# Key selection in another order: shortest block first beside the recurrence, twelve rounds of the longest block in the mixers' end

## The chip, the cores and the metric

The kernel runs on one core of a Trainium2 chip. Its metric is the device time of one execution in microseconds (us), here as the median of several runs. Work is spread by hand over five engines that run on their own and meet at semaphores: PE (TensorE, the matmuls), DVE (VectorE), ACT (ScalarE), POOL (GpSimd) and SP (SyncE, which issues the DMAs). Each engine works through its own instructions strictly in the order in which the program lists them.

## The reference

Two model blocks run one after the other on 512 tokens of width 1024. The second has two layers, and each layer has three mixers side by side: a recurrence (RWKV), a sparse attention (DSA) and a retention. The change concerns the choice of keys in the sparse attention. For every query, an index score is computed against all visible keys, the 128 best keys are kept, and attention runs over these alone:

```python
topk = min(B_TOPK_MAX, n_keys // 4)        # 128 of 512
def one_block(args):                       # 128 queries
    ...
    score = jnp.where(visible[None], score, -jnp.inf)
    _, idx = lax.top_k(score, topk)
    valid = idx <= q_pos[None, :, None]
    c_sel = jax.vmap(lambda cb, ib: cb[ib])(c, idx)
    logits = jnp.einsum('bqhc,bqkc->bqhk', q_lat_b, c_sel)
    logits = jnp.where(valid[:, :, None, :], logits, -jnp.inf)
    prob = jax.nn.softmax(logits, axis=-1)
    o_lat = jnp.einsum('bqhk,bqkc->bqhc', prob, c_sel)
```

The recurrence, whose work lies beside the selection, is computed in chunks of 64 steps, by products of 64x64 matrices:

```python
def step(S, inp):
    r_t, w_t, k_t, v_t, a_t, b_t = inp
    sa = jnp.einsum('bhvk,bhk->bhv', S, a_t)
    S = S * w_t[:, :, None, :] + sa[..., None] * b_t[:, :, None, :] + v_t[..., None] * k_t[:, :, None, :]
    return S, jnp.einsum('bhvk,bhk->bhv', S, r_t)
```

## The kernel before, in words

The second block is a row of stages with a barrier of all engines behind each: a chain of dense layers, then for each layer three mixer stages, `rwkv_prepare_stage`, `rwkv_recurrence_stage` and `mixers_end_stage`, and again a chain. No scheduler decides the order: each engine's instructions are written out by hand in each stage.

**Selection.** The queries are in four blocks of 128. Block 0 sees at most 128 keys and needs no choice; blocks 1, 2 and 3 have score tiles of 256, 384 and 512 columns. The class `Select` (from L2140) finds the 128 best keys of a row in 16 rounds of 8: `max` (L2158) takes the eight largest scores, `match_replace` (L2160) overwrites them by a mark. Behind a block's sixteenth round one `tensor_scalar` (L2164) turns the marked scores into an additive mask, which is what the attention later adds to its logits. The two instructions of a round wait for each other by semaphores ("found", "marked"), and all run on DVE. There are 48 rounds in each layer: block 3 first, then 2, then 1. A method `rounds(dve, count)` writes the next `count` of them.

**Recurrence.** DVE's program in `rwkv_recurrence_stage` calls `select.rounds` between its own steps, so that the rounds lie in gaps where DVE would wait for PE. Four token tiles go through in two pairs ("lanes"): (0, 1), then (2, 3). In each pair DVE masks PE's products (L2770), adds the terms z1 to z5 of a matrix inverse one after the other (L2774; the term is added for both tiles of the pair, and PE's next product waits for it), and finishes the transition matrices (L2830, L2834). The rounds stand as 3 ahead of the first pair, then 2, 2, 2, 2, 2, 2, 2, 3 behind the steps of each pair, and 5 between the pairs. Those behind z1, z2 and z3 are what lies ahead of the additions of z2, z3 and z4; those behind MRK, the third mask, are ahead of z1. A loop over the seven chunk boundaries (q = 1 to 7) follows: PE makes the next state (L2661), DVE adds a term (L2843), PE uses it at once for the state after; DVE also adds each chunk's output (L2845) and has one round at the end of each pass.

**Mixers' end.** DVE first normalises the recurrence's output (L3184, L3200), then works through a stream of 40 score tiles that PE makes: 16 of retention and 24 of attention (6 heads in each of 4 blocks). Index 0 to 5 are retention, then attention and retention alternate. `evict(i)` (L3146 for attention, L3154 for retention) takes tile i out of PSUM, `negate(i)` (L3161) makes the softmax shift. For the attention tile u DVE then divides by the sum (L3213, L3217, from which PE's transpose of u starts) and copies out the finished head u - 2 (L3166). ACT does the exponential in between. Three PSUM banks hold score tiles, so PE may be at most three tiles ahead of DVE's evictions:

```python
for i in range(4, R0 + 1):        # R0 = 6
    evict(i)
    negate(i)
for i, (kind, u) in enumerate(stream):
    ...
    if i + 1 < N:
        evict(i + 1)
```

Here i = 4 and 5 are retention tiles and i = 6 is the first attention tile. Heads u = 0 to 5 belong to block 0, u = 18 to 23 to block 3.

Of the kernel before, what the change touches and what calls it, by code (L numbers as in the profile page):

```python
# [44 lines left out]
class Span:  # L45


    def __init__(self, tokens):
        self.tokens = tokens
        self.banks = -(-tokens // 512)  # L50
        self.width = tokens // self.banks
# [2079 lines left out]
TOPK = 128  # L2131
# [8 lines left out]
class Select:  # L2140
# [1 line left out]


    SIGNALS = ("found", "marked", "keys_ready")
    BLOCKS, ROUNDS = (3, 2, 1), TOPK // 8

    def __init__(self, nc, m, s):
        self.nc, self.w, self.s, self.n = nc, Dsa(m), s, 0

    def rounds(self, dve, count):  # L2150
        for _ in range(count):
            i, r = self.n // self.ROUNDS, self.n % self.ROUNDS
            if i == len(self.BLOCKS):
                return
            score = self.w.score[self.BLOCKS[i]]
            if self.n:
                dve.wait_ge(self.s["marked"], self.n)
            self.nc.vector.max(self.w.top, score).then_inc(self.s["found"], 1)  # L2158
            dve.wait_ge(self.s["found"], self.n + 1)
            self.nc.vector.match_replace(score, self.w.top, score, TAKEN).then_inc(self.s["marked"], 1)  # L2160
            self.n += 1
            if r == self.ROUNDS - 1:
                dve.wait_ge(self.s["marked"], self.n)
                self.nc.vector.tensor_scalar(score, score, 0.5 * (HIDDEN + TAKEN), NEG, ALU.is_gt, ALU.mult).then_inc(  # L2164
                    self.s["keys_ready"], 1)

# [283 lines left out]
def rwkv_recurrence_stage(nc, m, layer):  # L2450
# [34 lines left out]
    with stage(nc, f"rwkv_rec{layer}", "v_turned", "b_turned", "k_turned", "a_turned", "tok_v", "tok_b", "tok_k", "tok_a",  # L2485
# [278 lines left out]

        @block.vector
        def _(dve):
            select = Select(nc, m, s)

            def masked(dst, src, mask):
                return nc.vector.tensor_tensor(by_parity(dst), by_bank(src), spread2(mask), ALU.mult)  # L2770
# [68 lines left out]
            for q in range(1, CHUNKS):  # L2839
                t, now = q // 2, slice(64 * q, 64 * q + 64)  # L2840
                if q + 1 < CHUNKS:
                    dve.wait_ge(s["s_made"], q)
                    nc.vector.tensor_tensor(state(q + 1), s_bank(q), of_chunk(w.N, q), ALU.add).then_inc(s["s_out"], 1)  # L2843
                dve.wait_ge(s["ys_made"], q)
                nc.vector.tensor_tensor(w.v[:, :, now], w.v[:, :, now], ys_bank(q), ALU.add).then_inc(s["ys_out"], 1)  # L2845
                select.rounds(dve, 1)
            select.rounds(dve, 3 * Select.ROUNDS)


class Late:  # L2850
# [23 lines left out]
def mixers_end_stage(nc, m, layer, d):  # L2874
# [9 lines left out]
    C, H, NB, NK = 3, 6, SEQ // QB, SEQ // P  # L2884
# [21 lines left out]
    with stage(nc, f"mixers_end{layer}", "w_loaded", "const_loaded", "mean_psum", "centred", "f_squared", "f_sums", "f_root",  # L2906
# [1 line left out]
               "c_psum", "tok_ready", "q_psum", "q_out", "scored", "evicted",  # L2908
               "shift_ready", "exp_done", "own", "prob_ready", "probT_psum", "probT_ready", "out_psum", "out_ready",
               "weighed", "y_ready", "y_squared", "y_sums", "y_root", "y_factor", "y_spread", "y_normed", "final_psum",  # L2910
               "done") as (block, s):
        @block.sync
        def _(sp):
            sp.dma_start(e.both, d["dsa_w"][layer]).then_inc(s["w_loaded"], 16)
# [219 lines left out]
        @block.vector  # L3134
        def _(dve):
            own = Own(dve, s["own"])

            def evict(i):
                kind, u = stream[i]
                dve.wait_ge(s["scored"], i + 1)  # L3140
                if kind == "dsa":
                    b, h = dsa[u]
                    n = (b + 1) * QB
                    if u >= LB:
                        dve.wait_ge(s["probT_psum"], u - LB + 1)
                    nc.vector.tensor_tensor_reduce(out=e.logits[u % LB][:, 0:n], in0=m.ps[:, bank(i), 0:n], in1=keys[b],  # L3146
# [16 lines left out]
            def keep(u):  # L3163
                b, h = dsa[u]
                dve.wait_ge(s["out_psum"], u + 1)
                nc.vector.tensor_copy(e.olat[:, h, b * QB:(b + 1) * QB], m.ps[:, 4 + u % 2, 0:QB]).then_inc(s["out_ready"], 1)  # L3166
# [34 lines left out]
            for i in range(4, R0 + 1):  # L3201
                evict(i)
                negate(i)
            for i, (kind, u) in enumerate(stream):
                if i < R0:
                    continue
# [10 lines left out]
                nc.vector.tensor_scalar(x, x, total[u % LB], None, ALU.mult).then_inc(s["prob_ready"], 1)  # L3217
                if u >= 2:
                    keep(u - 2)
                if u in RWKV_OUT:  # L3220
                    to_rwkv_out(RWKV_OUT.index(u))
                elif u == RET_SUMS:
# [186 lines left out]
```

## Time and profile before

| | before |
|---|---|
| median of 3 runs | 3841.46 us (3838.23 to 3842.89) |
| the profiled execution | 3844.25 us, span 3842.5 us |
| PE busy | 3641.4 us, 95% of the span |
| DVE busy | 2069.6 us, 54% |
| ACT busy | 1392.0 us, 36% |
| mean granted clock of TensorE | 0.969 of full |

A profile shows one execution. The span runs from the first instruction to the last; the execution's own time is 1.75 us longer, and 2.79 us above the median of the runs. The share of busy time is an average over many stages: a matmul counts as busy while others are queued behind it, and its end is modelled. What limits a stage is read from that stage alone, from what ended each engine's idle time. In a timeline row, the first number is the start in us from the span's start, the second how long the instruction (or the merged group of xcount) took; a bracket at the end holds the idle time of the engine before it and what released it. No bracket means that the engine went on without a pause.

### The profile page before, as it was taken

What the parts mean: (1) busy time and instruction counts of PE and PEld (TensorE: products, weight loads), DVE (VectorE), ACT (ScalarE), POOL (GpSimd) and SP (SyncE); (2) the same over time, 40 slices, a digit from 0 to 9 for tenths busy, and PEclk for the clock granted to TensorE, in tenths of its full rate; (3) what the DMA queues carried; (4) which work ended last, traced back from release to release, by engine and by line L of the source; (5) the groups of instructions that cost most, each with busy time, mean ns of one, the idle gap of its engine ahead of it and who ended that gap; (6) DMA issues with size and microseconds to landing.
All of it is one profiled execution on the core that took longest, in us unless ns stands there. A gap on an engine that the chain in (4) does not pass through costs nothing. (4 is left out here: it accounts for less than half of the span.)

```text
span 3842.5 us, 61888 instructions
## 1 busy us (share of the span) xinstructions
PE 3641.4 (95%) x26432; PEld 3156.0 (82%) x26432; DVE 2069.6 (54%) x3468; ACT 1392.0 (36%) x2229; POOL 83.0 (2%) x137
## 2 busy tenths in 40 slices
PE   8999999899999998999997889999999997889998
PEld 8999999788899997888866668888888865668886
DVE  6757653544476636443368554444443368665443
ACT  6634332544343324222233343223232233343321
POOL 0000000111000000000001000000000000000000
PEclk9999999999899998999988999999999997999999
DMA  4232232222222232333310023333333310013332
GB/s 142 72 94 77 89 92 85 73 67 74 77 65 90 90 93 75 99 93 105 99 32 3 17 83 99 96 93 102 99 92 97 107 48 2 18 57 97 99 94 77
DMA packets 86849, 303.75 MB, mean 79 GB/s; under 512 B 9632, under 2 KB 9760, under 8 KB 86320
## 3 DMA queue, kind: packets, MB, share of 16 engines
q1 hardware_dynamic: 86576, 299.80, 25.4%
q8 instruction: 209, 3.42, 0.4%
q14 instruction: 64, 0.52, 0.0%
HBM read 297.63 MB, written 2.13 MB: 78 GB/s over the span
## 5 line engine op out<-in xcount | busy, mean ns | idle before, releaser
L625 DVE TENSOR_TENSOR two_w_lo<-one_raw,two_w_hi 128x1024 fp32r<-128x1024 f32 (+1 forms) x336 | 403.1, 1200 | 797.5 <-ACT two_w_hi L617 794.5
L640 PE MATMUL psum<-two_x_hi,two_w_hi 128*128 128x512 f32 x1768 | 690.4, 391 | 1.1 <-DVE two_rows L1157 0.9
L640 PE MATMUL psum<-two_x_hi,two_w_lo 128*128 128x512 f32 x1768 | 687.9, 389 | 0.0
L640 PE MATMUL psum<-two_x_lo,two_w_hi 128*128 128x512 f32 x1768 | 687.9, 389 | 0.0
L617 ACT CAST two_w_hi<-one_raw 128x1024 fp32r<-128x1024 f32 (+1 forms) x336 | 344.3, 1026 | 836.8 <-PE psum L640 826.3
L1903 PE MATMUL psum<-one_x_hi,one_w_hi 128*128 128x264 f32 x1376 | 392.7, 285 | 7.4 <-DVE one_x_lo L725 7.1
L640 PEld LDWEIGHTS psum<-two_x_hi,two_w_hi 128*128 128x128 f32 x1768 | 331.9, 188 | 72.2 <-issue 1.4
L1903 PE MATMUL psum<-one_x_lo,one_w_hi 128*128 128x264 f32 x1376 | 390.6, 284 | 0.0
L1903 PE MATMUL psum<-one_x_hi,one_w_lo 128*128 128x264 f32 x1376 | 390.4, 284 | 0.0
L640 PEld LDWEIGHTS psum<-two_x_lo,two_w_hi 128*128 128x128 f32 x1768 | 331.9, 188 | 70.0 <-issue 1.4
L640 PEld LDWEIGHTS psum<-two_x_hi,two_w_lo 128*128 128x128 f32 x1768 | 331.8, 188 | 69.1
L640 PE MATMUL psum<-two_h_hi,two_w_hi 128*128 128x512 f32 x832 | 325.4, 391 | 15.4 <-DVE two_w_lo L625 15.4
L640 PE MATMUL psum<-two_h_hi,two_w_lo 128*128 128x512 f32 x832 | 324.6, 390 | 0.0
L640 PE MATMUL psum<-two_h_lo,two_w_hi 128*128 128x512 f32 x800 | 312.3, 390 | 0.0
L1903 PEld LDWEIGHTS psum<-one_x_hi,one_w_hi 128*128 128x128 f32 x1376 | 259.8, 189 | 9.9 <-DVE one_x_lo L725 9.3
L1903 PEld LDWEIGHTS psum<-one_x_lo,one_w_hi 128*128 128x128 f32 x1376 | 260.0, 189 | 0.0
L1903 PEld LDWEIGHTS psum<-one_x_hi,one_w_lo 128*128 128x128 f32 x1376 | 258.8, 188 | 0.0
L625 DVE TENSOR_TENSOR one_w_lo<-one_raw,one_w_hi 128x1024 fp32r<-128x1024 f32 (+2 forms) x148 | 173.6, 1176 | 132.9 <-ACT one_w_hi L617 131.1
L1903 PE MATMUL psum<-one_h_hi,one_w_hi 128*128 128x264 f32 x704 | 200.1, 284 | 2.4 <-ACT one_pads L2002 2.4
L1903 PE MATMUL psum<-one_h_lo,one_w_hi 128*128 128x264 f32 x704 | 200.4, 285 | 0.0
L1903 PE MATMUL psum<-one_h_hi,one_w_lo 128*128 128x264 f32 x704 | 199.7, 284 | 0.0
L640 PEld LDWEIGHTS psum<-two_h_hi,two_w_hi 128*128 128x128 f32 x832 | 156.9, 189 | 49.8 <-DVE two_w_lo L625 17.2
(486 smaller groups left out, 6709.4 us busy)
## 6 DMA issues: line engine op xcount, KB each, us to landing
one_raw<-in_swi_in SPq DMA_DIRECT2D x172, 512.0 KB, 3.6
one_raw<-in_ffn_in SPq DMA_DIRECT2D x88, 512.0 KB, 3.7
one_raw<-in_swi_out SPq DMA_DIRECT2D x64, 448.0 KB, 3.3
one_raw<-in_mix_in SPq DMA_DIRECT2D x54, 512.0 KB, 3.6
one_raw<-in_attn_w SPq DMA_DIRECT2D x32, 512.0 KB, 3.8
one_raw<-in_swi_out SPq DMA_DIRECT2D x32, 512.0 KB, 3.6
one_raw<-in_ffn_out SPq DMA_DIRECT2D x32, 448.0 KB, 3.4
one_raw<-in_lru_w SPq DMA_DIRECT2D x24, 512.0 KB, 3.7
```

The source lines that it names most:

```text
L617: self.nc.scalar.copy(self.place(u)[0], self.m.raw[:, u % self.RAW, 0:self.cols(u)]).then_inc(self.s["w_hi"], 1)
L625: self.nc.vector.tensor_tensor(lo, self.m.raw[:, u % self.RAW, 0:self.cols(u)], hi.bitcast(FP32), ALU.subtract).then_inc(self.s["w_lo"], 1)
L640: last = self.nc.tensor.matmul(self.m.ps[:, bank, :], a[:, w], b[:, k0 + k, :], start=(start and k == 0 and q == 0), stop=(stop and k == n ...
L1903: ins = nc.tensor.matmul(m.ps[:, bank + h, 0:HALF], a[:, w], b[:, k0 + k, cols[h]], start=(start and q == 0), stop=(stop and q == 2))
```

## The change

`Select` takes the blocks in the order 1, 2, 3 and is made for a range of rounds: the first 36 (blocks 1 and 2, and 4 rounds of block 3) are written in the recurrence, the other 12 of block 3 in the mixers' end. The loop over the chunks no longer has rounds. In the mixers' end 2 rounds stand behind each of the evictions 4, 5 and 6, and one behind the division of each of the heads u = 0 to 5. A wait for block 3's mask stands ahead of the evictions of that block.

```diff
-    BLOCKS, ROUNDS = (3, 2, 1), TOPK // 8
-
-    def __init__(self, nc, m, s):
-        self.nc, self.w, self.s, self.n = nc, Dsa(m), s, 0
+    BLOCKS, ROUNDS = (1, 2, 3), TOPK // 8
+    BESIDE_RECURRENCE = 36
+
+    def __init__(self, nc, m, s, first, end):
+        self.nc, self.w, self.s, self.n, self.first, self.end = nc, Dsa(m), s, first, first, end
...
-            if i == len(self.BLOCKS):
+            if self.n == self.end:
                 return
...
-            if self.n:
-                dve.wait_ge(self.s["marked"], self.n)
+            if self.n > self.first:
+                dve.wait_ge(self.s["marked"], self.n - self.first)
...
-            select = Select(nc, m, s)
+            select = Select(nc, m, s, 0, Select.BESIDE_RECURRENCE)
...
                 nc.vector.tensor_tensor(w.v[:, :, now], w.v[:, :, now], ys_bank(q), ALU.add).then_inc(s["ys_out"], 1)
-                select.rounds(dve, 1)
-            select.rounds(dve, 3 * Select.ROUNDS)
...
-               "done") as (block, s):
+               "done", *Select.SIGNALS) as (block, s):
...
+            select = Select(nc, m, s, Select.BESIDE_RECURRENCE, 3 * Select.ROUNDS)
...
                     n = (b + 1) * QB
+                    if b == NB - 1:
+                        dve.wait_ge(s["keys_ready"], 1)
...
             for i in range(4, R0 + 1):
                 evict(i)
                 negate(i)
+                select.rounds(dve, 2)
...
                 if u >= 2:
                     keep(u - 2)
+                select.rounds(dve, 1)
                 if u in RWKV_OUT:
```

How the rows of DVE's program move is shown at three places. In all of them `two_keys` holds the scores and masks, and a MAX is named by its eight results alone, so that a round's width is read from the MATCH_REPLACE under it.

The first is DVE in the recurrence's first pair, from the last of four decay products (L2780) over two rounds to the addition of z2. Before:

```order
L2780 TENSOR_TENSOR two_ring<-two_low,two_high 128x384
L2158 MAX two_keys<-two_keys 128x8
L2160 MATCH_REPLACE two_keys<-two_keys 128x512
L2158 MAX two_keys<-two_keys 128x8
L2160 MATCH_REPLACE two_keys<-two_keys 128x512
L2774 TENSOR_TENSOR two_work<-psum,two_work 128x384 x2
```

With the change:

```order
L2781 TENSOR_TENSOR two_ring<-two_low,two_high 128x384
L2159 MAX two_keys<-two_keys 128x8
L2161 MATCH_REPLACE two_keys<-two_keys 128x256
L2159 MAX two_keys<-two_keys 128x8
L2161 MATCH_REPLACE two_keys<-two_keys 128x256
L2775 TENSOR_TENSOR two_work<-psum,two_work 128x384 x2
```

The rows stand in the same places, and the rounds are half as wide (256 columns for 512). So are the two rounds ahead of z1 and the two ahead of z3. In the second pair it is the other way round: one of the two rounds ahead of its z2 is 512 wide where it was 256, and both ahead of its z3 are.

The second place is DVE where the loop over the chunks begins, from the second pair's last transition matrix (L2830). Before:

```order
L2830 TENSOR_TENSOR two_high<-psum,two_ring 128x384
L2834 TENSOR_TENSOR two_low<-two_low,psum 128x2x3x64
L2843 TENSOR_TENSOR two_misc<-psum,two_high 128x192
L2845 TENSOR_TENSOR two_low<-two_low,psum 128x3x64
L2158 MAX two_keys<-two_keys 128x8
L2160 MATCH_REPLACE two_keys<-two_keys 128x256
L2843 TENSOR_TENSOR two_misc<-psum,two_high 128x192
```

With the change:

```order
L2831 TENSOR_TENSOR two_high<-psum,two_ring 128x384
L2835 TENSOR_TENSOR two_low<-two_low,psum 128x2x3x64
L2844 TENSOR_TENSOR two_misc<-psum,two_high 128x192
L2846 TENSOR_TENSOR two_low<-two_low,psum 128x3x64
L2844 TENSOR_TENSOR two_misc<-psum,two_high 128x192
```

The rounds between a pass's two additions and the next pass are gone.

The third is DVE in the mixers' end, from the eviction of tile 6 (two ISA rows, with the shift behind them) over that of tile 7 and the first division to the next attention tile's eviction or, with the change, the round ahead of it. Before:

```order
L3146 ISA two_high,stat<-psum,causal 128x128
L3146 ISA stat 128x1
L3161 TENSOR_SCALAR stat<-stat 128x1
L3154 TENSOR_TENSOR two_ring<-psum,two_ring 128x128
L3213 RECIPROCAL stat<-stat 128x1
L3217 TENSOR_SCALAR two_high<-two_high,stat 128x128
L3146 ISA two_high,stat<-psum,causal 128x128
```

With the change:

```order
L3148 ISA two_high,stat<-psum,causal 128x128
L3148 ISA stat 128x1
L3163 TENSOR_SCALAR stat<-stat 128x1
L2159 MAX two_keys<-two_keys 128x8
L2161 MATCH_REPLACE two_keys<-two_keys 128x512
L2159 MAX two_keys<-two_keys 128x8
L2161 MATCH_REPLACE two_keys<-two_keys 128x512
L3156 TENSOR_TENSOR two_ring<-psum,two_ring 128x128
L3216 RECIPROCAL stat<-stat 128x1
L3220 TENSOR_SCALAR two_high<-two_high,stat 128x128
L2159 MAX two_keys<-two_keys 128x8
L2161 MATCH_REPLACE two_keys<-two_keys 128x512
```

Two rounds now stand behind the shift of tile 6, as they do behind the evictions of tiles 4 and 5, and one behind the division of each of the first six heads.

## Rows read from the trace of the kernel before

**Rows 1.** Windows (us; PE, PEld, DVE, ACT, POOL busy (instructions); clock, DMA, GB/s), both layers

```profile
2043.00:2149.00 106.00, 85.46 (x2892) 81.38 (x2892) 87.82 (x216) 35.27 (x76) 15.24 (x16) 0.93 0.02 4
2173.60:2205.50 31.90, 27.72 (x119) 14.67 (x119) 23.52 (x95) 10.65 (x39) 0.00 (x0) 1.00 0.00 1
3351.10:3383.00 31.90, 27.73 (x118) 14.68 (x119) 23.48 (x95) 10.69 (x39) 0.00 (x0) 1.00 0.00 1
```

**Rows 2.** Timeline of DVE (start us, us, instruction, idle before): rounds and a rewrite

```profile
2046.21 0.68 DVE L2158 MAX8 two_keys<-two_keys 128x8 f32<-128x512 f32 x1
2047.72 0.69 DVE L2158 MAX8 two_keys<-two_keys 128x8 f32<-128x512 f32 x1
...
2081.71 0.43 DVE L2164 TENSOR_SCALAR two_keys<-two_keys 128x512 f32<-128x512 f32 x1
...
2119.59 0.42 DVE L2158 MAX8 two_keys<-two_keys 128x8 f32<-128x256 f32 x1
2120.56 0.43 DVE L2158 MAX8 two_keys<-two_keys 128x8 f32<-128x256 f32 x1
```

**Rows 3.** Timeline of PE: its waits for DVE in the recurrence

```profile
2065.40 0.91 PE L2518 MATMUL psum<-two_work,two_ring 64*64 64x64 f32 x24 [1.01 <-DVE two_work L2774]
...
2071.20 1.61 PE L2518 MATMUL psum<-two_work,two_wide 64*64 64x64 f32 x48 [2.09 <-DVE two_work L2774]
...
2075.03 0.92 PE L2532 MATMUL psum<-identity,two_work 64*64 64x64 f32 x24 [2.22 <-DVE two_work L2774]
...
2113.18 0.92 PE L2518 MATMUL psum<-two_work,two_ring 64*64 64x64 f32 x24 [0.90 <-DVE two_work L2774]
...
2119.35 0.91 PE L2532 MATMUL psum<-identity,two_work 64*64 64x64 f32 x24 [1.05 <-DVE two_work L2774]
```

**Rows 4.** Timeline of DVE: the recurrence's loop over chunks

```profile
2139.38 0.36 DVE L2843 TENSOR_TENSOR two_misc<-psum,two_high 128x192 f32<-128x192 f32 x1 [3.84 <-PE psum L2661]
...
2145.29 0.35 DVE L2843 TENSOR_TENSOR two_misc<-psum,two_high 128x192 f32<-128x192 f32 x1
...
2146.67 0.35 DVE L2843 TENSOR_TENSOR two_misc<-psum,two_high 128x192 f32<-128x192 f32 x1
...
2148.38 0.35 DVE L2845 TENSOR_TENSOR two_low<-two_low,psum 128x192 f32<-128x192 f32 x1
```

**Rows 5.** Timeline of PE: the same loop

```profile
2138.33 0.90 PE L2661 MATMUL psum<-two_high 64*64 64x64 f32 x12 [0.57 <-ACT two_high L2722]
...
2145.69 0.56 PE L2661 MATMUL psum<-two_misc,two_high 64*64 64x64 f32 x12 [0.47 <-DVE two_misc L2843]
```

**Rows 6.** Timeline of DVE: mixers' end, evictions 4 and 5 together, then 7

```profile
2173.61 0.75 DVE L3154 TENSOR_TENSOR two_ring<-psum,two_ring 128x256 f32<-128x256 f32 x2
...
2175.18 0.29 DVE L3154 TENSOR_TENSOR two_ring<-psum,two_ring 128x128 f32<-128x128 f32 x1 [0.43 <-PE psum L2956]
```

**Rows 7.** Timeline of DVE: idle in the attention loop, last row the second layer

```profile
2176.17 0.29 DVE L3146 CUSTOM_DVE_ANT_0 two_high<-psum,causal 128x128 f32<-128x128 f32 x1 [0.31 <-PE psum L2952]
...
2179.41 0.69 DVE L3154 TENSOR_TENSOR two_ring<-psum,two_ring 128x512 f32<-128x512 f32 x1 [1.31 <-PE psum L2956]
...
2182.20 0.69 DVE L3154 TENSOR_TENSOR two_ring<-psum,two_ring 128x512 f32<-128x512 f32 x1 [1.10 <-PE psum L2956]
...
2183.90 0.29 DVE L3146 CUSTOM_DVE_ANT_0 two_high<-psum,causal 128x128 f32<-128x128 f32 x1 [0.42 <-PE psum L2952]
...
2185.07 0.56 DVE L3154 TENSOR_TENSOR two_ring<-psum,two_ring 128x384 f32<-128x384 f32 x1 [0.68 <-PE psum L2956]
...
2190.85 0.42 DVE L3154 TENSOR_TENSOR two_ring<-psum,two_ring 128x256 f32<-128x256 f32 x1 [0.55 <-PE psum L2956]
...
3356.88 0.69 DVE L3154 TENSOR_TENSOR two_ring<-psum,two_ring 128x512 f32<-128x512 f32 x1 [1.31 <-PE psum L2956]
```

**Rows 8.** Windows: TensorE's clock after PE sat waiting for DVE in the recurrence

```profile
2098.00:2100.00 2.00, 0.30 (x10) 0.33 (x12) 1.99 (x6) 0.48 (x1) 0.18 (x1) 1.00 0.00 0
2101.00:2103.00 2.00, 2.00 (x43) 2.00 (x41) 1.79 (x5) 0.64 (x2) 2.00 (x3) 0.50 0.00 0
```

More of the change, by code:

```diff
@@ L2152, in rounds @@
             i, r = self.n // self.ROUNDS, self.n % self.ROUNDS
-            if i == len(self.BLOCKS):
+            if self.n == self.end:
                 return
             score = self.w.score[self.BLOCKS[i]]
-            if self.n:
-                dve.wait_ge(self.s["marked"], self.n)
+            if self.n > self.first:
+                dve.wait_ge(self.s["marked"], self.n - self.first)
             self.nc.vector.max(self.w.top, score).then_inc(self.s["found"], 1)
-            dve.wait_ge(self.s["found"], self.n + 1)
+            dve.wait_ge(self.s["found"], self.n - self.first + 1)
             self.nc.vector.match_replace(score, self.w.top, score, TAKEN).then_inc(self.s["marked"], 1)
@@ L2162, in rounds @@
             if r == self.ROUNDS - 1:
-                dve.wait_ge(self.s["marked"], self.n)
+                dve.wait_ge(self.s["marked"], self.n - self.first)
                 self.nc.vector.tensor_scalar(score, score, 0.5 * (HIDDEN + TAKEN), NEG, ALU.is_gt, ALU.mult).then_inc(
```

## The prediction

> **What bounds the kernel now.** The page says PE 95% busy, but the change lies in two stages of each layer where other things decide, so I read the windows over these stages first, then the timeline of DVE and of PE in them, row by row, for the brackets: who was idle, and who ended it. In the recurrence DVE is busy for 87.82 of 106 us, and in the first 32 us of the attention stream of the mixers' end for 23.52 of 31.9, with PE at 27.72; the second layer repeats these numbers [rows 1]. A share of 74% looks like room for more work on DVE. The brackets say whether it is: in the recurrence PE waits for DVE's additions, 1.01 us ahead of z2, 2.09 and 2.22 us behind it, and 0.90 and 1.05 us in the second pair [rows 3], so DVE's rounds are on the path there. In the mixers' end DVE waits for PE, but shortly and often [rows 7].
>
> **The price of a round.** A round and the next depend on each other, so its price is the distance of two starts: 2046.21 to 2047.72, 1.51 us at 512 columns, and 2119.59 to 2120.56, 0.97 us at 256 [rows 2]. A round of 512 in the place of one of 256 costs 0.54 us, and the reverse gives it back. The mask behind the last round takes 0.43 us [rows 2]. The number of rounds does not change. What changes is where 12 of the widest stand, and what is narrow where DVE is late.
>
> **Recurrence, first pair.** 16 rounds become 256 wide. Where DVE then waits for PE, nothing comes of it; the 2 rounds each ahead of z1, z2 and z3 are followed by an addition for which PE waits [rows 3], and DVE goes from one to the next without a pause. So 6 x 0.54 = 3.2 us are gained: 1.1 us a step, against waits of PE of 1.01, 2.09 and 2.22 us, so that PE can follow. For the other 10 rounds of that width I take nothing (a few tenths at the first masks at most); the 9 of 384 stand where they stood.
>
> **Recurrence, second pair.** One round ahead of z2 and two ahead of z3 grow to 512, again where PE waits [rows 3]: 3 x 0.54 = 1.6 us lost. Behind z3 fewer rounds remain or none, but DVE waited for PE there: nothing.
>
> **Loop over the chunks.** One pass takes 2146.67 - 2145.29 = 1.38 us with a round in it [rows 4]. Without it, the chain is PE's product (0.56 us), its hand-over to DVE (the product of 2138.33 + 0.90 = 2139.23 was taken up at 2139.38: 0.15 us), DVE's addition (0.36 us) and the hand-over back (2145.29 + 0.35 = 2145.64 to 2145.69: 0.05 us) [rows 4, 5]: 1.12 us. Five such distances give 5 x 0.26 = 1.3 us. The last addition started 2148.38 - 2146.67 = 1.71 us after the last state, held up by the sixteenth round and the mask; now it starts after 1.12 us: 0.6 us. Together 1.9 us. At half the clock the product takes 0.90 us [rows 5], a pass 1.46 us, and nothing but the last 0.6 would be left, which is the lower bound.
>
> The recurrence thus gains 3.2 - 1.6 + 1.9 = 3.5 us a layer (bounds 2.0 and 5: half the steps, or with small gains at the first and last masks).
>
> **Mixers' end, six rounds behind evictions 4 to 6.** Before, evictions 4 and 5 follow each other at 2173.61 and tile 7 is evicted at 2175.18, with only 0.43 us of idle time ahead of it [rows 6]. Now six rounds, 6 x 1.51 = 9.1 us, lie in between. Tile 5's eviction waits behind two rounds, and what waits for it is PE's retention product of that tile, then the next score, which may be only three tiles ahead. The division of head 0 stands behind the last two; PE's first transpose waits for that division, and every later score of the stream stands behind that transpose on PE. Nothing else is in PE's queue. The only cover is the 0.43 us: **+8.6 us**. Its lower bound is 6 us, if PE could use the first two rounds' time for products it has in hand.
>
> **Mixers' end, one round behind heads 0 to 5.** 6 x 1.51 + 0.43 = 9.5 us. The round stands behind a division, which starts PE's transpose; so PE works on while DVE runs the round, and DVE's idle time ahead of the following evictions is used up first. These are 0.31 us (head 0), 1.31 (1), 1.10 (2), 0.42 + 0.68 (3) and 0.55 (5) [rows 7]; head 4 has none, since there DVE writes the recurrence's output. 9.5 - 4.4 = **+5.1 us**. Bounds: 1 us, if later pauses of DVE take more of it, and 9.5 us, if PE's scores arrive later by as much, as the division that starts them does.
>
> I cost at nothing: the wait ahead of block 3's evictions (the mask is written at head 5, that block begins at head 18, and if it came late, a stall of 0.43 us would show once), the reordered blocks themselves, and the three semaphores. No DMA and no other engine's program changes, and the next chain stage begins behind a barrier, so that nothing there can take up the delay.
>
> **Sum.** A layer: -3.5 + 8.6 + 5.1 = +10.2 us; two layers +20.4 us. Against the profiled execution (3844.25 us) that is 3864.7; this execution is 2.8 us over the median of the runs, so from 3841.46 I come to **3862 us**.
>
> **Which engine has room: a rule against the sum.** The rows show DVE busy 83% beside the recurrence and 74% in the attention stream, where PE is at 87% [rows 1]. The Trainium skill, page "Perfetto Trace Analysis", section Optimization Strategy, says that where the most contended engine changes over time, interleaving the regimes may help; by it, work of DVE taken from the stage where DVE is contended to one where PE is should gain time. Against this the brackets of DVE show pauses of 0.3 to 1.3 us only, none of them as long as a round [rows 7], and the first six rounds stand where there is hardly any [rows 6].
>
> **Rivals.**
>
> *The rounds are hidden in the mixers' end.* What decides is whether PE has queued work that needs none of DVE's evictions for as long as the rounds last: 3 us from the eviction of tile 4 on, then once for every head. For it speaks DVE's share of 74% [rows 1]; against it the limit of three score tiles and the 0.43 us [rows 6]. Then only the recurrence's part is left, with the small gains of the masks 3.5 to 5 us a layer, say 4.4: 3841.5 - 8.8 = 3832.7 us. Chance 0.07. The skill's rule above would end here.
>
> *Later pauses take up the second six.* DVE is ahead of or behind PE by turns in this stage; what is late at heads 0 to 5 could be regained up to head 10. Then these cost 1 us instead of 5.1: +6.1 a layer, 3853.7 us. Chance 0.18.
>
> *The clock falls.* While DVE runs the last rounds, PE has only tile 8's score left and sits from about 2178.5 (tile 5 evicted at 2174.0 + 3.0 + 0.4, then two products) to 2184.5 (the division of head 0, 8.6 us later than before), 6 us of nothing. When it sat waiting for DVE around 2098 in the recurrence (0.30 busy of 2 us), the granted clock behind it was 0.50, the level of 1.2 GHz, and 1.00 ahead of it; the stream of the mixers' end ran at 1.00 [rows 1, 8]. At half clock PE's 27.72 us for the stretch's 11 heads, 2.5 us a head, become 5 us, more than DVE's 3.1 us a head with a round, so one head or one and a half at that level cost 2 to 3 us a layer: 3866 to 3868 us, and more if it happens twice. Chance 0.20. The Trainium skill, page "TensorE: Matmul & The Clock Gate", section Part 1, says that idling throttles the engine and activity releases it; this case's rows agree (0.50 behind the wait).
>
> *The rounds do not fit in the range given.* If fewer stood in the recurrence, the sum would grow by 1.5 us for each; the order shows 36 and 12, so I give it no chance of its own.
>
> **How the numbers follow.** My forecast has 0.55, the clock 0.20, the later pauses 0.18, the hidden rounds 0.07. The range of 8 in 10 runs from the case of the later pauses with the recurrence at its best (3850) to the clock's with two falls (3873). A measurement of this kernel tells about 0.2%, 7.7 us, from no change: under 3833.8 is faster, over 3849.1 slower. All cases but the hidden rounds are over it; with their low tails given to "same": faster 0.05, same 0.07, slower 0.88.
>
> **What would show it.** In the changed profile: DVE's additions of z1 to z3 in the first pair some 3 us earlier against the stage's start; passes of the chunk loop at 1.1 us; a gap of some 10 us instead of 1.6 between the evictions of tile 4 and tile 7, with PE waiting for DVE in it; DVE without idle time from head 0 to head 6. I am wrong if PE is busy beside the six rounds, if the whole mixers' end is longer by less than 8 us a layer, or if the recurrence is shorter by over 6.

## The result, and the profile after

The changed kernel takes **3865.09 us** (median of 4 runs, 3858.57 to 3872.63), the kernel before on the same chip 3839.85 us (3836.92 to 3842.89). The ratio is 1.0069, 95% interval 1.0057 to 1.0082: slower by 25 us, against a forecast of 3862 and a range of 3850 to 3873.

| | changed kernel |
|---|---|
| the profiled execution | 3872.63 us, span 3870.8 us |
| PE busy | 3663.7 us, 95% |
| DVE busy | 2070.7 us, 53% |
| ACT busy | 1391.7 us, 36% |
| mean granted clock of TensorE | 0.962 of full |

The profiled execution is 7.5 us above the median of the runs, so the lengths below add up to 28 us and not to 25. DVE's work is the same and PE's has grown by 22 us, with the same number of instructions on both. The two products of a score tile of 512 columns took 1.12 us where the clock was 1.00 and 2.07 us where it was 0.50 (PE, tile 11 before and after), so the first question is where the clock went.

To see which stage lost, I measure each from a fixed row of DVE: the recurrence from its first decay product to the first centring of the mixers' end, the mixers' end from there to the next chain's first addition. These three rows of the first layer, before (timeline of DVE):

```profile
2043.00 1.24 DVE L2780 TENSOR_TENSOR two_ring<-two_ring,two_high 128x384 f32<-128x384 f32 x1 [0.89 <-PEq L87]
...
2151.99 0.69 DVE L3184 SCALAR_TENSOR_TENSOR two_ring<-psum,two_low 128x512 f32<-128x512 f32 x1 [3.26 <-PE psum L2997]
...
2245.55 2.50 DVE L1120 TENSOR_TENSOR two_h_lo<-two_y,two_h_hi 128x512 fp32r<-128x512 f32 x4 [1.60 <-ACT two_h_hi L1010]
```

and in the changed kernel:

```profile
2037.84 1.25 DVE L2781 TENSOR_TENSOR two_ring<-two_ring,two_high 128x384 f32<-128x384 f32 x1 [0.89 <-PEq L87]
...
2139.95 0.69 DVE L3186 SCALAR_TENSOR_TENSOR two_ring<-psum,two_low 128x512 f32<-128x512 f32 x1 [2.52 <-PE psum L2996]
...
2253.59 2.50 DVE L1120 TENSOR_TENSOR two_h_lo<-two_y,two_h_hi 128x512 fp32r<-128x512 f32 x4 [1.62 <-ACT two_h_hi L1010]
```

The recurrence went from 108.99 to 102.11 us (-6.9), the mixers' end from 93.56 to 113.64 (+20.1). The second layer by the same rows: 109.18 to 104.25 (-4.9) and 93.66 to 118.83 (+25.2). These sum to +33.4; the unchanged part ahead of the first recurrence was 5.2 us shorter in this execution (2037.84 for 2043.00), a difference between executions, and the span grew by 28.3.

**The recurrence.** Its chunk loop answers to [rows 4] (timeline of DVE):

```profile
2134.00 0.36 DVE L2844 TENSOR_TENSOR two_misc<-psum,two_high 128x192 f32<-128x192 f32 x1 [0.32 <-PE psum L2662]
...
2135.02 0.36 DVE L2844 TENSOR_TENSOR two_misc<-psum,two_high 128x192 f32<-128x192 f32 x1 [0.32 <-PE psum L2662]
2135.37 0.35 DVE L2846 TENSOR_TENSOR two_low<-two_low,psum 128x192 f32<-128x192 f32 x1
2136.05 0.36 DVE L2844 TENSOR_TENSOR two_misc<-psum,two_high 128x192 f32<-128x192 f32 x1 [0.32 <-PE psum L2662]
...
2137.07 0.35 DVE L2846 TENSOR_TENSOR two_low<-two_low,psum 128x192 f32<-128x192 f32 x1 [0.32 <-PE psum L2673]
```

At full clock a pass takes 1.02 us where it took 1.38, and DVE now waits for PE in it. In the first pair, counted from the decay product, z1, z2 and z3 are added 2.4, 3.5 and 4.6 us earlier (19.38, 24.03 and 26.79 us for 21.80, 27.51 and 31.34).

**The mixers' end.** DVE's rows that answer to [rows 6], evictions 4 and 5 with a round's start between them, then evictions 6 and 7:

```profile
2161.43 0.42 DVE L3156 TENSOR_TENSOR two_ring<-psum,two_ring 128x256 f32<-128x256 f32 x1
2161.77 0.69 DVE L2159 MAX8 two_keys<-two_keys 128x8 f32<-128x512 f32 x1
...
2164.68 0.42 DVE L3156 TENSOR_TENSOR two_ring<-psum,two_ring 128x256 f32<-128x256 f32 x1
...
2167.92 0.28 DVE L3148 CUSTOM_DVE_ANT_0 two_high<-psum,causal 128x128 f32<-128x128 f32 x1
...
2171.22 0.28 DVE L3156 TENSOR_TENSOR two_ring<-psum,two_ring 128x128 f32<-128x128 f32 x1
```

From eviction 4 to eviction 7 it is 9.8 us, where it was 1.57. PE in the same stretch:

```profile
2165.15 0.65 PE L2986 MATMUL psum<-two_ring,two_misc 128*64 128x256 f32 x2 [2.18 <-DVE two_ring L3156]
2165.72 0.49 PE L2951 MATMUL psum<-two_other,two_low 128*128 128x128 f32 x2
2171.95 0.48 PE L2966 MATMUL psum<-identity,two_high 128*128 128x128 f32 x1 [5.73 <-DVE two_high L3220]
```

It waits 2.18 us for tile 5 and 5.73 us for the division of head 0, with nothing ahead of these in its queue that it could do. Then the clock (windows, columns as in [rows 1]):

```profile
2164.00:2166.00 2.00, 0.85 (x4) 0.47 (x4) 1.96 (x6) 0.00 (x0) 0.00 (x0) 1.00 0.00 0
2166.00:2168.00 2.00, 0.21 (x2) 0.02 (x1) 1.93 (x5) 0.00 (x0) 0.00 (x0) 0.67 0.00 0
2168.00:2172.00 4.00, 0.05 (x1) 0.06 (x1) 3.83 (x13) 0.49 (x2) 0.00 (x0) 0.50 0.00 0
2172.00:2190.00 18.00, 17.37 (x37) 7.78 (x37) 12.92 (x43) 3.69 (x14) 0.00 (x0) 0.50 0.00 1
2190.00:2192.00 2.00, 2.00 (x7) 0.68 (x5) 1.90 (x7) 0.10 (x1) 0.00 (x0) 0.86 0.00 0
```

The granted clock goes to 0.50, the level of 1.2 GHz, while PE waits, and is back at 1.00 only behind 2190, some 24 us later. That stretch covers heads 0 to 4. A second one of some 10 us follows (0.50 from 2202 to 2210, between the levels in the 2 us on either side). Now DVE waits again, for scores made at half clock:

```profile
2177.72 0.69 DVE L3156 TENSOR_TENSOR two_ring<-psum,two_ring 128x512 f32<-128x512 f32 x1 [1.21 <-PE psum L2955]
...
2181.80 0.69 DVE L3156 TENSOR_TENSOR two_ring<-psum,two_ring 128x512 f32<-128x512 f32 x1 [1.01 <-PE psum L2955]
```

So the pauses of 1.31 and 1.10 us [rows 7] are still there, although DVE has a round more per head.

**The second layer** has one thing more, early in its mixers' end. DVE, then PE:

```profile
3339.66 1.29 DVE L3156 TENSOR_TENSOR two_ring<-psum,two_ring 128x512 f32<-128x512 f32 x2 [4.65 <-DMA two_ring<-in_ret_const]
```

```profile
3340.40 1.55 PE L2986 MATMUL psum<-two_ring,two_misc 128*64 128x512 f32 x2 [2.07 <-DVE two_ring L3156]
...
3343.46 5.28 PE L2922 MATMUL psum<-masks,two_work 128*128 128x2 f32 x24
```

The first retention tile is multiplied by a table of 1 MB that is loaded at the stage's start (L2914). DVE waited 4.65 us for it, PE 2.07 us for DVE, and the squares' sums behind it ran at half clock. Before, no eviction waited for that DMA.

### The profile page after: what moved, and what is told of

Same layout as the page of the kernel before. It is cut to its first block and busy times, and to the rows that moved or that the text cites. A ratio compares the mean times of both kernels' runs of the same rounds, so it can differ in the third digit from the quotient of the medians.

```text
span 3870.8 us, 61888 instructions
## 1 busy us (share of the span) xinstructions
PE 3663.7 (95%) x26432; PEld 3166.7 (82%) x26432; DVE 2070.7 (53%) x3468; ACT 1391.7 (36%) x2229; POOL 83.0 (2%) x137
```

## The experiments

All stand against the kernel before on the same chip: 3841.09 us for the first four, 3841.17 for the next four, 3841.6 for the last three. The first four ran on one chip, the next four on another, the last three on a third, so that kernels of different groups are compared through the kernel before. The ratio given is not the quotient of the two medians, and the two can differ by some 2 us. By the spread of the runs I put what two medians of one group can tell apart at some 4 us (an estimate); stage lengths are read from one profile each.

**1. No rounds in the mixers' end.** Block 3 gets 4 rounds of 16 and no mask: the last 12 rounds, the mask's rewrite and the wait for it are left out.

```diff
-            select = Select(nc, m, s, Select.BESIDE_RECURRENCE, 3 * Select.ROUNDS)
...
-                select.rounds(dve, 2)
...
-                select.rounds(dve, 1)
```

> The changed kernel without the 12 rounds in the mixers' end and without the wait for them: block 3 keeps 4 of its 16 rounds and its scores are never made a mask, so this part of the selection is left out. What remains of the change is the recurrence alone. Theory (the recurrence gives 5 to 7 us a layer, as the two profiles show, because the clock stays up there): 10 to 14 us under the kernel before, 3826 to 3830 us. Rival (only the 3.5 us a layer that the sum had, the rest was a chance of that one profile): 3833 us. Second rival (the second layer's 7 us of half clock early in the mixers' end come from the missing rounds of the chunk loop and not from the rounds in the end): then the wait for the retention table and the half clock behind it are still there, and 3833 to 3837 us.

Measured: 3833.89 us, ratio 0.9975 (0.9966 to 0.9983). That is 7.2 us by the medians and 9.6 by the ratio, 3.6 to 4.8 a layer: what the recurrence gains. The 10 to 14 us of the theory did not come; the rival's 3833 us did. The mixers' end is as before (93.34 and 93.04 us), so whatever the changed kernel loses, it loses through the 12 rounds.

**2 and 3. Half of the rounds each.** The six behind evictions 4 to 6 alone, and the six behind heads 0 to 5 alone. The other six are left out, and with them block 3's mask and the wait for it. The first diff makes the one, the second the other:

```diff
-                select.rounds(dve, 1)
```

```diff
-            select = Select(nc, m, s, Select.BESIDE_RECURRENCE, 3 * Select.ROUNDS)
+            select = Select(nc, m, s, Select.BESIDE_RECURRENCE, 3 * Select.ROUNDS - 6)
...
-                select.rounds(dve, 2)
```

> The changed kernel with the six rounds behind the evictions 4, 5 and 6 alone; the six behind heads 0 to 5, the mask of block 3 and the wait for it are left out. Theory (six rounds on the path, and the clock falls behind PE's pause of 6 us): 2 x 8.6 = 17 us over the kernel without rounds in the end, and 2 to 4 us a layer more for the half clock: 21 to 25 us over it, with a stretch at 0.50 from PE's pause on. Rival (the clock has no part in it): 17 us over it and no lower clock in the attention stream than before.

> The changed kernel with the six rounds behind heads 0 to 5 alone (now rounds 37 to 42 of the selection); those behind the evictions, the mask of block 3 and the wait for it are left out. Theory (DVE's pauses cover 4.4 of 9.1 us, and without the long pause of PE the clock stays up): 2 x 4.7 = 9 us over the kernel without rounds in the end, clock 1.00 in the stream. Rival (a round behind each head alone keeps PE so little busy that the clock falls): 15 us and more over it, with 0.50 in the stream.

Measured: 3857.97 us, ratio 1.0041 (1.0028 to 1.0053), and 3851.35 us, ratio 1.0024 (1.0016 to 1.0033). Against the kernel without rounds this is +24.1 and +17.5 us. The first is as the theory had it; the second is the rival's. Windows of the second layer in the kernel with the six in the loop show why:

```profile
3348.00:3350.00 2.00, 0.94 (x6) 0.49 (x4) 1.59 (x8) 0.65 (x3) 0.00 (x0) 1.00 0.00 0
3350.00:3352.00 2.00, 1.75 (x5) 0.67 (x5) 1.91 (x7) 0.00 (x0) 0.00 (x0) 0.82 0.00 0
3352.00:3364.00 12.00, 11.66 (x23) 4.69 (x23) 8.30 (x27) 3.05 (x11) 0.00 (x0) 0.50 0.00 0
3364.00:3366.00 2.00, 2.00 (x8) 1.11 (x7) 1.93 (x4) 0.00 (x0) 0.00 (x0) 0.77 0.00 0
```

One round ahead of head 1's eviction was enough here: PE is idle for half of 3348 to 3350, and the clock is at 0.50 behind it for over 12 us. PE's longest single wait there is 1.31 us, for head 1's division.

**4. A filler in PE's pause.** The changed kernel with five products of 512 columns, whose results nothing reads, ahead of the first transpose.

```diff
+                if u == 0:
+                    pe.wait_ge(s["normed"], C)
+                    for _ in range(5):
+                        nc.tensor.matmul(m.ps[:, 2, :], m.head_ones, w.v[:, 0, :], start=True, stop=True)
                 transpose(u)
```

> The changed kernel with five matmuls of 512 columns on PE ahead of its first transpose in the attention, into a bank that this transpose overwrites: they fill the pause of 5.7 us in which PE waits for DVE's rounds, and compute nothing that is used. Theory (the pause makes the clock fall, and the half clock is part of the loss): the clock is 1.00 behind the pause, the stream of the mixers' end is 3 to 5 us a layer shorter than in the changed kernel, 3855 to 3859 us. Rival (DVE's rounds set the time in this stretch whatever the clock): 3865 us as the changed kernel, or more. Second rival (the clock falls all the same, later in the stretch): the stretch at 0.50 begins later, and 1 to 2 us a layer are gained at most.

Measured: 3867.54 us, ratio 1.0061 (1.0048 to 1.0074): no gain. Windows of its first layer:

```profile
2168.00:2174.00 6.00, 5.36 (x14) 2.23 (x14) 5.76 (x17) 0.49 (x2) 0.00 (x0) 1.00 0.01 3
2174.00:2178.00 4.00, 1.52 (x7) 0.92 (x7) 3.51 (x14) 0.65 (x3) 0.00 (x0) 0.89 0.00 0
2178.00:2194.00 16.00, 15.59 (x31) 6.87 (x32) 11.32 (x36) 3.05 (x11) 0.00 (x0) 0.50 0.00 0
```

The filler did hold the clock in the long pause. Then PE was busy for 1.52 of 4 us around heads 0 and 1, where rounds stand too, and the clock fell there instead: the fall came some 7 us later, counted from the first centring, and was not taken away.

**5. The order alone.** The kernel before with the blocks in the order 1, 2, 3, and all 48 rounds where it had them.

```diff
-    BLOCKS, ROUNDS = (3, 2, 1), TOPK // 8
+    BLOCKS, ROUNDS = (1, 2, 3), TOPK // 8
```

> The shortest block first, but all 48 rounds where the kernel before has them (none in the mixers' end). The prediction's prices: first pair -3.2, second pair +1.6, and the rounds of the chunk loop and behind it are now 512 wide instead of 256: six passes and the last round by 0.54 us each, +3.8. Together +2.2 us a layer, 3843 to 3847 us. Rival: the recurrence gained more than 3.5 us in the changed kernel because the narrow rounds of the first pair give back more than 3.2 us (PE regains full clock earlier, or the first masks come earlier): then -1 us a layer or less here, 3836 to 3840 us.

Measured: 3846.73 us, ratio 1.0018 (1.0009 to 1.0027): the prediction's prices, and no gain from narrow rounds that the sum did not have. The chunk loop in its profile:

```profile
2139.16 0.35 DVE L2843 TENSOR_TENSOR two_misc<-psum,two_high 128x192 f32<-128x192 f32 x1
...
2141.08 0.35 DVE L2843 TENSOR_TENSOR two_misc<-psum,two_high 128x192 f32<-128x192 f32 x1
```

A pass takes 1.92 us: 1.38 [rows 4] and the 0.54 us by which a round of 512 is longer than one of 256. Up to the chunk loop this kernel was 1.6 and 0.9 us faster than before, for the 1.6 of -3.2 + 1.6.

**6. The table in two halves.** The changed kernel with the retention table's first half loaded ahead of the attention's weights, its second half behind them and waited for only at retention tile 8.

```diff
+            sp.dma_start(e.consts[:, 0:2 * SEQ], d["ret_const"][:, 0:2 * SEQ]).then_inc(s["const_loaded"], 16)
             sp.dma_start(e.both, d["dsa_w"][layer]).then_inc(s["w_loaded"], 16)
-            sp.dma_start(e.consts, d["ret_const"]).then_inc(s["const_loaded"], 16)
+            sp.dma_start(e.consts[:, 2 * SEQ:4 * SEQ], d["ret_const"][:, 2 * SEQ:4 * SEQ]).then_inc(s["const_rest"], 16)
...
+                    if u == NR // 2:
+                        dve.wait_ge(s["const_rest"], 16)
```

> The changed kernel with the retention table loaded in two halves, the first ahead of the DSA weights, the second waited for only at retention tile 8. Theory: DVE's wait for the table (1.41 us in the first layer, 4.65 us in the second) is on the path and, in the second layer, starts a stretch of PE at half clock; both go: 3 to 8 us less than the changed kernel, 3857 to 3862 us. Rival: the wait of 4.65 us was this one execution's, and in most PE is as late as the table: within 2 us of the changed kernel, 3863 to 3867 us.

Measured: 3866.36 us, ratio 1.0066 (1.0054 to 1.0079). The wait shrank (timeline of DVE, second layer), and the time did not:

```profile
3331.67 1.29 DVE L3160 TENSOR_TENSOR two_ring<-psum,two_ring 128x512 f32<-128x512 f32 x2 [0.45 <-DMA two_ring<-in_ret_const]
```

The rival holds: 4.65 us was this one execution's. In the other 17 stages with the unsplit table and the shorter recurrence (nine profiles) the wait is 0.4 to 2.5 us.

**7 and 8. The same 12 rounds in DVE's pauses.** In the kernel without rounds, DVE's two longest waits in this stage stand ahead of the attention stream:

```profile
2160.42 0.69 DVE L3193 TENSOR_TENSOR two_other<-two_other,psum 128x512 f32<-128x512 f32 x1 [5.75 <-PE psum L3018]
...
2167.00 0.69 DVE L3199 TENSOR_TENSOR two_ring<-two_ring,psum 128x512 f32<-128x512 f32 x1 [5.27 <-PE psum L2929]
```

So three rounds go behind eviction 2 and three behind eviction 3, one ahead of the wait for the table, and 2, 2 and 1 into three later pauses (2.98, 3.20 and 2.39 us), where DVE waits for sums and spreads of the retention's output. Kernel 8 has the table in two halves too.

```diff
+            select.rounds(dve, 1)
             dve.wait_ge(s["const_loaded"], 16)
...
             evict(2)
+            select.rounds(dve, 3)
...
             evict(3)
+            select.rounds(dve, 3)
...
                 negate(i)
-                select.rounds(dve, 2)
...
-                select.rounds(dve, 1)
...
                 elif u == RET_SUMS:
+                    select.rounds(dve, 2)
...
+                    select.rounds(dve, 2)
                     to_retained_out(0)
...
+                    select.rounds(dve, 1)
                     to_retained_out(1)
```

> The changed kernel with the same 12 rounds of block 3 put where the kernel without them shows DVE waiting for PE: 1 ahead of the wait for the retention table, 3 behind eviction 2 (pause 5.75 us), 3 behind eviction 3 (5.27 us), and 2, 2 and 1 in the later pauses of 2.4 to 3.2 us. Theory (a round costs what it lies on the path of PE's transposes and scores, and the clock falls because PE starves): hidden, and the time of the kernel without the rounds, 3832 to 3838 us, faster than before. Rival: any 18 us more of DVE in this stage cost most of their length, since the pauses are PE's own dependences on other engines: 3845 us or more.

> The rounds in the pauses and the table in two halves together. Theory: the table's wait is only 0.4 to 2 us a layer in kernels whose end is not delayed, and the first of the rounds lies in it: 0 to 4 us under the kernel with the rounds in the pauses alone. Rival: the two halves add an issue on SP and change nothing else: equal within 1 us.

Measured: **3835.06 us**, ratio 0.9984 (0.9975 to 0.9993), and **3833.05 us**, ratio 0.9982 (0.9973 to 0.9991). Both beat the kernel before and the changed one, and stand within 1.2 us of the kernel without rounds by the medians, 3 us above it by the ratios: the same 18 us of DVE's work in each layer now cost 0 to 3 us in the whole. The pauses in kernel 7 (timeline of DVE, first layer):

```profile
2153.09 0.69 DVE L3198 TENSOR_TENSOR two_other<-two_other,psum 128x512 f32<-128x512 f32 x1 [0.32 <-PE psum L3018]
...
2161.28 0.69 DVE L3205 TENSOR_TENSOR two_ring<-two_ring,psum 128x512 f32<-128x512 f32 x1 [2.45 <-PE psum L2929]
```

and its attention stream (windows):

```profile
2162.00:2180.00 18.00, 16.39 (x76) 8.00 (x72) 12.57 (x48) 4.96 (x20) 0.00 (x0) 1.00 0.00 1
2180.00:2205.00 25.00, 20.67 (x122) 13.48 (x121) 21.31 (x76) 12.15 (x32) 0.00 (x0) 1.00 0.00 1
2205.00:2230.00 25.00, 21.89 (x147) 15.76 (x148) 18.48 (x66) 12.12 (x29) 0.00 (x0) 1.00 0.00 1
```

5.75 us of waiting became 0.32 and 5.27 became 2.45. The two additions stand 11.1 and 19.3 us behind the first centring, against 12.5 and 19.1 without rounds, so nothing is late, and the clock stayed at 1.00. In the second layer kernel 7 waited 2.54 us for the table and its sums ran at half clock behind that; its mixers' end took 98.5 us there, and 94.3 in kernel 8. In the whole the split table's gain can't be told: 2 us between the medians, with nearly equal ratios.

**9 to 11. The rounds' price at full clock.** Fillers again: in kernel 9 the five products with the six rounds behind evictions alone, in kernel 10 one product of 256 columns ahead of the transposes of heads 1 to 6 with the six rounds in the loop alone, in kernel 11 both fillers in the changed kernel. In 9 and 10 the other six rounds are left out as in 2 and 3.

```diff
+                if 1 <= u <= 6:
+                    if u >= 2:
+                        pe.wait_ge(s["probT_ready"], u - 1)
+                    nc.tensor.matmul(m.ps[:, 2 + u % 2, 0:256], m.head_ones, w.v[:, 0, 0:256], start=True, stop=True)
                 transpose(u)
```

> Only the six rounds behind evictions 4 to 6, and five products of 512 columns, whose results nothing reads, in PE's pause ahead of the first transpose. Theory: the rounds cost 8.6 us a layer by themselves, and what the kernel with these six rounds showed beyond it (11.1 and 9.6 us a layer in its profile, against the kernel without rounds) is a stretch of PE at half clock behind the pause; the filler holds the clock at 1.00 there, so the profile shows +8.2 to +9 us a layer and no level of 0.50 between heads 0 and 4, and the time falls by 1 to 5 us, to 3853 to 3857. Rival: the clock falls later all the same, or the extra is DVE's: 3857 to 3861 us.

> Only the six rounds behind heads 0 to 5, and one product of 256 columns, whose result nothing reads, ahead of the transposes of heads 1 to 6. Theory: the predicted 5.1 us a layer held at full clock (the profile of the kernel with these six rounds shows heads 1 us longer or less at 1.00, and 1.3 to 2.4 us longer at 0.50), and the other 3 us are the half clock; if the filler holds the clock, +4.5 to +6 us a layer and 3843 to 3847 us. Rival: PE has too little idle time ahead of the transposes for the filler to hold the clock, or the filler itself is on the path: +8 us a layer or more, 3850 to 3856 us.

> The changed kernel with both fillers, the five products in the pause ahead of the first transpose and the one ahead of the transposes of heads 1 to 6. Theory: without the half clock the mixers' end is longer by the predicted 13.7 us a layer: 3858 to 3863 us. Rival: the clock falls all the same behind a later head, as it did with the five products alone: 3865 us or more.

Measured: 3849.73 us, ratio 1.0027 (1.0018 to 1.0036); 3850.73 us, ratio 1.0025 (1.0016 to 1.0034); 3867.05 us, ratio 1.0062 (1.0050 to 1.0075). The first is 8.2 us under kernel 2 by the medians, 5 by the ratios, as much as the theory had or more. The other two are their rivals': the clock fell in the first layer of kernel 10 and in both of kernel 11, as it did, later than in kernel 2, in the first of kernel 9. But in the second layer of kernels 9 and 10 it was at 1.00 from head 0 on, behind the rounds of kernel 9 and throughout those of kernel 10 (windows, kernel 9 and then kernel 10):

```profile
3350.00:3352.00 2.00, 0.15 (x2) 0.00 (x0) 1.93 (x5) 0.00 (x0) 0.00 (x0) 1.00 0.00 0
3352.00:3354.00 2.00, 1.67 (x5) 0.92 (x6) 1.93 (x5) 0.00 (x0) 0.00 (x0) 0.50 0.00 0
...
3356.00:3380.00 24.00, 21.63 (x79) 10.23 (x78) 17.72 (x67) 6.82 (x28) 0.00 (x0) 1.00 0.00 0
```

```profile
3342.00:3376.00 34.00, 29.21 (x149) 15.39 (x148) 25.23 (x81) 9.37 (x30) 0.00 (x0) 1.00 0.00 1
```

In kernel 9 the filler did not hold the clock in the pause itself: it was at 0.50 for some 3 us there and back at 1.00 ahead of head 0.

Each head's division follows a reciprocal (L3213 before, L3216 in the changed kernel). Its start, counted from the first centring, shows what is lost where (us; the last line is the next chain's first addition):

| head | before, layer 2 | 9, layer 2 | 10, layer 2 | 2, layer 1 | 3, layer 1 | changed, layer 1 |
|---|---|---|---|---|---|---|
| 0 | 23.47 | 31.58 | 23.36 | 31.62 | 21.78 | 31.46 |
| 2 | 28.10 | 35.89 | 29.02 | 37.98 | 28.66 | 38.38 |
| 4 | 33.63 | 41.42 | 36.37 | 45.91 | 37.02 | 47.55 |
| 8 | 45.28 | 53.06 | 50.59 | 57.55 | 53.30 | 63.06 |
| 14 | 64.96 | 72.75 | 68.62 | 75.57 | 72.98 | 84.93 |
| end | 93.66 | 101.45 | 97.33 | 104.29 | 101.69 | 113.64 |

(The first layer before reads 23.40, 28.03, 33.56, 45.21, 64.86 and 93.56.) With the clock at 1.00 from head 0 on, the six rounds behind the evictions cost 8.1 us at head 0 and 7.8 at head 8 and at the end; the six in the loop cost 5.3 us at head 8 and 3.7 at the end, the filler included. Where the clock fell, the same rounds cost 12.3 and 10.6 us up to head 8 (kernel 2, first and second layer; 10.7 and 8.9 by the end) and 8.1 us (kernel 3, both layers). Each is one stage; kernel 1, without rounds, has 45.04 and 46.30 at head 8, so that 1 us says nothing.

The end of the stage is not as good a measure as head 8, because the stretch from head 10 to head 14 varies without these rounds too. Windows over it, before (first layer) and in kernel 10 (second layer):

```profile
2205.00:2216.00 11.00, 9.84 (x62) 7.29 (x60) 4.16 (x17) 6.89 (x14) 0.00 (x0) 0.84 0.00 1
```

```profile
3384.00:3395.00 11.00, 10.01 (x72) 7.21 (x71) 5.62 (x26) 8.10 (x18) 0.00 (x0) 1.00 0.00 1
```

Before, the clock falls to 0.50 there for some 3 us and the five heads take 13.5 us from the first division to the last; in kernel 10's second layer it does not, and they take 11.9. Kernel 1 in its second layer and kernel 5 in both have no rounds in this stage; their clock stays up there, and they take 11.9 as well.

## Why the prediction was right, and where it was not

The time came out 3 us above the forecast. That it came so near is in part luck: a term of 2 us or more that the sum had at nothing is made up for by others. Part by part, per layer:

| term | predicted | measured |
|---|---|---|
| recurrence | -3.5 | -3.6 by the medians of kernel 1; -4.7 by the median of 22 stages |
| six rounds behind evictions | +8.6 | +7.8 to +8.1 at full clock (one stage) |
| six rounds behind heads | +5.1 | +5.3 at full clock (one stage, filler included) |
| clock in the heads | nothing (a rival: 2 to 3) | 2 to 7 |

**Recurrence.** Between the two pairs and the chunk loop the sum was -3.2 + 1.6 = -1.6; eleven kernels with this recurrence (22 stages) have a median of 95.0 us up to the chunk loop, against 96.4 and 96.9 before: -1.6. Its parts are less exact: the first pair alone gained up to 4.6 us in the changed kernel. The loop was mis-sized: "Together 1.9 us" is some 3.5 (the loop and what lies behind it up to the centring: 9.0 us, the median of 22, for 12.6 and 12.3). A pass is 1.02 us and not 1.12, 0.1 less than the sum of its steps. Another 1 us is the clock again, this time as a gain: from the last addition to the first centring it is 3.6 us before and in kernel 5, with the clock at 0.50, and 2.65 us in the 18 of the 22 stages in which it is at 0.98 or more. The sum had no term for it. The 22 stages vary from 100.1 to 105.9 us; what makes them vary was not settled.

**The first six rounds** went as written: PE had tile 8's score left, waited 2.18 and 5.73 us, and nothing covered 9.1 us of rounds but 0.43 us and a little more. Next to nothing of it is given back later, 8.1 us at head 0 being 7.8 at the end.

**The rounds behind the heads** follow the sum only while the clock is full. Then DVE's idle time goes into them, and 5.3 us are lost up to head 8 (kernel 10, second layer). That the end shows only 3.7 is no sign of the rival of the later pauses: the 1.6 us lie between heads 10 and 14, where its clock stayed up, and kernels without these rounds show them too. As soon as the clock falls, the step that fails is "DVE's idle time ahead of the following evictions is used up first": PE's scores come as much later as DVE does, and in the changed kernel DVE still waits 1.21 and 1.01 us where kernel 10's second layer has no wait. The sign "DVE without idle time from head 0 to head 6" was therefore wrong.

**The clock** was in the text as a rival with a chance of 0.20, and it is what happened: in both layers of each of the four profiles with all 12 rounds in these places (the changed kernel, 4, 6 and 11) the clock fell in the heads with rounds. The changed kernel's mixers' end grew by 20.1 us in the first layer and by 25.2 in the second; in the three kernels that add only fillers or the split table it grew by 15.3 to 18.0. Taking off 7.8 + 5.3 = 13.1 for the rounds, as if the two halves simply add, leaves 2 to 7, and in the second layer of the changed kernel the table's wait with its own half clock on top: there the second addition of the normalisation already stands 7.2 us later than before (26.52 us behind the first centring for 19.34). That this remainder is the clock's is argued from the rows: no run took the fall away in a kernel with all 12 rounds in these places. The rival priced "one head or one and a half" at half clock; the changed kernel's first stretch covered heads 0 to 4 and a second one followed. (Its 2.5 us a head are for 11 heads in the stretch of [rows 1]; DVE divides 12 there, which makes 2.3.) So the forecast's sum was right for the rounds within 1 us a layer and left out 2 or more for the clock, with a recurrence 1 us better than said; these cancel to 3 us in the whole (5, against the kernel before in the same runs). The Trainium skill, page "TensorE: Matmul & The Clock Gate", section Part 1, has idling throttle the engine; the rows agree (0.50 behind the wait at 2166), and they add that a pause of one round ahead of one eviction did it too (kernel 3).

**Interleaving.** The prediction set a rule of the Trainium skill (page "Perfetto Trace Analysis", section Optimization Strategy) against the sum. Kernels 7 and 8 are the rule's case: the same work, out of a stage where DVE is contended into one where PE is, gains 6 to 8 us of the kernel's time (the order of the blocks is changed in them too; by itself it cost 5 to 7, kernel 5). It holds by place and not by share: the first 32 us of the attention stream, at 74% of DVE [rows 1], had no pause as long as a round, while the normalisation ahead of them had two of over 5 us. The prediction's "pauses of 0.3 to 1.3 us only" is true of these 32 us; it did not look on either side of them, where the kernel before has the pauses that kernels 7 and 8 use.

## What to carry to other kernels

Work that is moved to an engine with room by its busy share must go where that engine's brackets show a wait longer than the work; the same 12 rounds cost some 30 us between the evictions and divisions of the first heads, and 0 to 3 us in pauses that the brackets name. Where PE is made to wait, count the clock beside the wait: here it raised the price of six rounds from 7.8 to 10.6 and 12.3 us and of the other six from 5.3 to 8.1 (up to head 8), and filling one pause only moved the fall to the next. A stage that starts faster can uncover a load that is issued at its start: with the clock below 1.00 in the 4 us behind the first centring, DVE waited 0.4 to 1.4 us for the table or not at all, and with the clock at 1.00, the table in one piece and no round ahead, 1.9 to 4.7 us.

## What the runs showed of the hardware

In the changed kernel the clock's return took longer than its fall: it fell within 2 us of a stretch in which PE was busy 0.85 of 2 us, and stayed at 0.50 for 18 us in which PE showed 17.37 us of work. In the second layer of kernel 9 it fell behind 0.15 of 2 us and was back some 3 us later. In the first layer of kernel 10 PE was busy 0.58 of 2 us once and the clock was low for some 6 us behind it; in its second layer 0.68 of 2 us (3358 to 3360) left it at 1.00. So the pause alone did not decide, and I can't say from these runs what did.

The retention table's 1 MB landed 5.2 and 5.4 us after its issue before, 6.3 and 7.8 us in the changed kernel, by the same queue with the same neighbours, and 5.3 and 5.4 us in kernel 4, which loads it as the changed kernel does: a difference between executions. Cutting it in two took DVE's wait from 4.65 to 0.45 us without any effect that the time shows.
